# Gate-row products of the output weights and sums of two scans: from GpSimd to VectorE

## The edit

The gate products of the output weights and the sums of the two scan directions are issued on VectorE in both units. The copies of the edge states in unit 1, the tiny reciprocal roots and the DMA issues stay on GpSimd. The product after each sum is planned for the same time as before.

```diff
--- before.py
+++ after.py
@@ -698,12 +698,6 @@
                     S.wait_ge(pool, "wo", (0, mc))
                 S.wait_ge(pool, "wo", (0, KC - 1))
             S.then_inc(pool.dma_start(out=GAb[:], in_=mods_d[which(u):which(u) + 1, 2 * D:3 * D].to_broadcast([128, D])), "m_ga", u, by=16)
-            yield PT[(u, "out", 0)] - 32
-            S.wait_ge(pool, "w_out", u)
-            S.wait_ge(pool, "m_ga", u)
-            for mc in range(KC):
-                S.then_inc(pool.tensor_tensor(out=w_out[:, mc, :], in0=w_out[:, mc, :], in1=GAb[:], op=ALU.mult), "wo", (u, mc))
-                yield PT[(u, "out", 0)] - 30 + 3 * mc
             for hb in range(2):
                 yield within((u, "out", hb * 4 + 3), 1) + 3.5
                 rsq(1, hb)
@@ -723,17 +717,15 @@
                     S.wait_ge(eng, f"x1o{tl // 2}", 0)
 
         def pool_rg(u, ch):
-            yield PT[(u, "rg", ch, 1, 1)] + 19.5
+            if u == 0:
+                return
+            yield PT[(u, "rg", ch, 1, 1)] + 18
             for dr in range(2):
                 S.wait_ge(pool, "rg_dve", ("scan", u, ch, dr))
                 if u == 1:
                     edge = rq[ring(u, ch, dr)][:].rearrange("p (r x) -> p r x", r=4)[:, :, 255 if dr == 0 else 0]
                     S.then_inc(pool.tensor_copy(out=rnn_o[:].rearrange("p (r d c) -> p r d c", r=4, d=2)[:, :, dr, ch], in_=edge),
                                "rnn_c", (ch, dr))
-            if u == 1:
-                S.wait_ge(pool, "rnn_c", (ch, 1))
-            r0, r1 = ring(u, ch, 0), ring(u, ch, 1)
-            S.then_inc(pool.tensor_tensor(out=rq[r0][:], in0=rq[r0][:], in1=rq[r1][:], op=ALU.add), "rg_sum", (u, ch))
 
         def pe_unit():
             xfree = [None, None]
@@ -1130,6 +1122,14 @@
                         S.then_inc(dve.tensor_tensor(out=rt[2 * i + part][:], in0=psX[XB[(u, "pj", key, hb)]][:], in1=tab[:, tok],
                                                      op=ALU.mult), "rope", (name, hb, part))
 
+        def dve_wo(u):
+            yield PT[(u, "out", 0)] - 32
+            S.wait_ge(dve, "w_out", u)
+            S.wait_ge(dve, "m_ga", u)
+            for mc in range(KC):
+                S.then_inc(dve.tensor_tensor(out=w_out[:, mc, :], in0=w_out[:, mc, :], in1=GAb[:], op=ALU.mult), "wo", (u, mc))
+                yield PT[(u, "out", 0)] - 30 + 3 * mc
+
         def dve_out(u):
             for hb in range(2):
                 for i in range(4):
@@ -1206,8 +1206,13 @@
                     way = slice(None) if dr == 0 else slice(None, None, -1)
                     S.then_inc(dve.tensor_tensor_scan(out=rq[r][:, way], data0=ra[r][:, way], data1=ri[r][:, way], initial=init,
                                                       op0=ALU.mult, op1=ALU.add), "rg_dve", ("scan", u, ch, dr))
-                yield PT[(u, "rg", ch, 1, 1)] + 22
-                S.wait_ge(dve, "rg_sum", (u, ch))
+                yield PT[(u, "rg", ch, 1, 1)] + (18 if u == 0 else 20)
+                S.wait_ge(dve, "rg_dve", ("scan", u, ch, 1))
+                if u == 1:
+                    S.wait_ge(dve, "rnn_c", (ch, 1))
+                S.then_inc(dve.tensor_tensor(out=rq[r0][:], in0=rq[r0][:], in1=rq[ring(u, ch, 1)][:], op=ALU.add), "rg_dve", ("sum", u, ch))
+                yield PT[(u, "rg", ch, 1, 1)] + (20 if u == 0 else 22)
+                S.wait_ge(dve, "rg_dve", ("sum", u, ch))
                 S.wait_ge(dve, "gy", (u, ch, 1))
                 if u == 1:
                     S.wait_ge(dve, "omm", (0, 7, 1))
@@ -1800,7 +1805,7 @@
             act_experts()
 
         def dve_program():
-            interleave(dve_mods(), *[f(u) for u in (0, 1) for f in (dve_main, dve_out, dve_norm2, dve_att)],
+            interleave(dve_mods(), *[f(u) for u in (0, 1) for f in (dve_main, dve_wo, dve_out, dve_norm2, dve_att)],
                        *[dve_rg(u, ch) for u in (0, 1) for ch in range(4)], dve_wk(),
                        timed(dve_route(0), T_ROUTE, ROUTE0))
             dve_experts()
```

## The computation

```python
def rglru_mixer(xr, yg, ...):
    hf = rglru_direction(xr, ..., h0_f, False)
    hb = rglru_direction(xr, ..., h0_b, True)
    o = ((hf + hb) * jax.nn.gelu(yg.astype(jnp.float32))).astype(xr.dtype)
    return o, hf[:, -1], hb[:, 0]

def trunk_layer(x, mods, lw, attend, h0_f, h0_b):
    sh1, sc1, ga1, sh2, sc2, ga2 = mods
    h = modulated_norm(x, g_mix, sh1, sc1)
    q, k, v, xr, yg = mixer_inputs(h, w_in, conv_w, conv_b)
    o_att = attend(q, k, v, attn_sink)
    o_rnn, hf, hb = rglru_mixer(xr, yg, ...)
    mix = jnp.concatenate([o_att, o_rnn.astype(o_att.dtype)], axis=-1)
    x = x + ga1 * jnp.einsum('bsm,md->bsd', mix, w_out)
    h2 = modulated_norm(x, g_ffn, sh2, sc2)
    x = x + ga2 * peer(h2, pq, psk, pu, pv)
    return x, k, v, hf, hb
```

## Where the time went without the edit

| | |
|---|---|
| measured time | 3034.39 us, median of 3 (3027.2 to 3310.66) |
| profiled execution | 3046.49 us, span of its slowest core 3045.5 us |
| TensorE busy | 2597.7 us, 85% |
| VectorE busy | 1911.3 us, 63% |
| ScalarE busy | 979.9 us, 32% |
| GpSimd busy | 249.5 us, 8% |
| chain that ended last | TensorE 63%, DMA 14%, VectorE 13%, issue 6%, ScalarE 2% |

### One profiled run, no edit

The page is one execution under the profiler, slowest core; times in us unless marked ns, Lnnn a source line. Parts: engine busy times, 40 slices in busy tenths (PEclk is TensorE's granted clock), DMA queues, the critical chain, the costliest instruction groups (busy, mean ns, idle before and its releaser), DMA issues.

```text
span 3045.5 us, 44768 instructions; the slowest of 8 cores (3022.5 to 3045.5 us)
## 1 busy us (share of the span) xinstructions
PE 2597.7 (85%) x13305; PEld 1236.7 (41%) x13305; DVE 1911.3 (63%) x5550; ACT 979.9 (32%) x1602; POOL 249.5 (8%) x357
## 2 busy tenths in 40 slices
PE   6777772764456899998899999999999999999997
PEld 2322241422224344444434445544444554444443
DVE  0153220698987578987458899847789983433334
ACT  2335432354535112433211144421124442211111
POOL 0222130211210000000000000000000000000000
PEclk8998776986568999999999999999999999999998
DMA  8989999698833977899977567876656787766662
GB/s 234 152 130 183 160 151 184 119 112 125 145 111 161 248 214 208 236 246 242 226 212 215 165 203 235 263 226 213 198 170 211 242 256 228 234 193 189 201 187 90
DMA packets 247642, 587.53 MB, mean 193 GB/s; under 512 B 14896, under 2 KB 148688, under 8 KB 217840
## 3 DMA queue, kind: packets, MB, share of 16 engines
q1 hardware_dynamic: 207840, 415.47, 46.7%
q0 software_dynamic: 39568, 169.20, 29.4%
HBM read 560.30 MB, written 158.37 MB: 236 GB/s over the span
## 4 chain that ended last, share of the span: by engine, by line
PE 63%; DMA 14%; DVE 13%; issue 6%; ACT 2%; SPq 1%; POOL 0%; another core or an unknown queue 0%; DVEq 0%; ACTq 0%; POOLq 0%
PE pp_psX L1519 24%; PE pp_psY L1530 24%; PE pp_psW L1508 3%; PE pp_psS L1486 2%; DMA sb_wk<-wk_scr 2%; PE pp_psX L772 2%; DMA sb_U<-u_scr 2%; PE pp_psW L523 2%; DMA sb_U<-peer_ut 2%; DMA sb_wqT<-w_qT 2%; PE pp_psX L756 1%; DMA x_scr<-sb_xo 1%; DVE sb_hotB L1723 1%; DMA sb_wr<-w_in 1%; PE pp_psX L801 1%
## 5 line engine op out<-in xcount | busy, mean ns | idle before, releaser
L1519 PE MATMUL pp_psX<-sb_h2T,sb_U 128*128 128x512 bf16 x4096 | 975.9, 381 | 52.9 <-DMA sb_U<-u_scr 49.8
L1530 PE MATMUL pp_psY<-sb_V,sb_P 128*128 128x512 bf16 x4096 | 967.7, 379 | 10.8 <-DVE sb_acc L1748 9.8
L1573 ACT ACTIVATE sb_gl<-pp_psX 128x512 bf16<-128x512 f32 x512 | 305.0, 597 | 1183.9 <-PE pp_psX L1519 1168.8
L1519 PEld LDWEIGHTS pp_psX<-sb_h2T,sb_U 128*128 128x128 bf16 x4096 | 393.1, 98 | 499.6 <-issue 67.6
L1530 PEld LDWEIGHTS pp_psY<-sb_V,sb_P 128*128 128x128 bf16 x4096 | 392.3, 98 | 453.8 <-issue 20.6
L1735 DVE TENSOR_TENSOR sb_P<-sb_gl,sb_Wc 128x512 bf16<-128x512 bf16 x512 | 216.2, 422 | 474.1 <-ACT sb_gl L1573 306.6
L1748 DVE TENSOR_TENSOR sb_acc<-pp_psY,sb_acc 128x512 f32<-128x512 f32 x480 | 329.5, 686 | 155.4 <-PE pp_psY L1530 152.5
L1565 ACT ACTIVATE sb_Wst<-pp_psW 128x512 bf16<-128x512 f32 x512 | 300.5, 596 | 312.7 <-PE pp_psW L1508 295.0
L1508 PE MATMUL pp_psW<-sb_hotA,sb_hotB 128*128 128x128 bf16 x2048 | 209.8, 229 | 21.5 <-DVE sb_hotB L1726 12.7
L1508 PEld LDWEIGHTS pp_psW<-sb_hotA,sb_hotB 128*128 128x128 bf16 x2048 | 160.9, 102 | 136.3 <-issue 46.1
L1723 DVE TENSOR_TENSOR sb_hotB<-sb_iota,sb_ijgT 128x1024 bf16<-128x1024 bf16 x256 | 184.1, 719 | 23.7 <-PE pp_psW L1508 23.4
(11 more groups left out here) (181 smaller groups left out, 2177.6 us busy)
## 6 DMA issues: line engine op xcount, KB each, us to landing
sb_U<-u_scr SPq DMA_DIRECT2D x240, 512.0 KB, 6.3
sb_V<-v_scr SPq DMA_DIRECT2D x120, 1024.0 KB, 6.8
gate_scr<-sb_Wst POOLq DMA_DIRECT2D x64, 1024.0 KB, 9.5
sb_Wc<-gate_scr SPq DMA_DIRECT2D x64, 1024.0 KB, 12.0
sb_wm<-w_mod SPq DMA_DIRECT2D x24, 1024.0 KB, 12.9
u_scr<-peer_ut POOLq DMA_DIRECT2D x48, 512.0 KB, 31.0
v_scr<-peer_vt POOLq DMA_DIRECT2D x48, 512.0 KB, 33.0
sb_wk<-wk_scr SPq DMA_DIRECT2D x16, 1024.0 KB, 12.2
```

Source lines behind the costliest of these rows:

```text
L1519: mm = pe.matmul(psX[n % 2][:], lhsT=U[n // 2 % NU][:, n % 2, kc, :], rhs=h2T[g % 2][:, kc, :], start=(kc == 0), stop=(kc == KC - 1))
L1530: mm = pe.matmul(psY[n % 2], lhsT=P[ch % 2][:, b, k * 128:(k + 1) * 128], rhs=V[(2 * ch + half) % 3][:, b, :], start=(b == 0), stop=(b == ...
L1573: S.then_inc(act.activation(out=gl[n % 3][:], in_=psX[n % 2][:], func=AF.Gelu_apprx_tanh), "gelu", n)
```

## Forecast, written ahead of the run

VectorE was taken to set the pace in unit 1 with the first routing: about 20 us of stalls go and 14.6 us of work comes, some 5 us less, so 3034 us becomes 3029 us; range 3014 to 3048.

## On the chip

Change in run time: -0.39%.

The kernel after takes 0.9961 of the time of the kernel before, 95% interval 0.9942 to 0.9980: about 12 us of 3034 us less (interval 6 to 18 us). The medians of all 17 runs each are 3027.6 us after and 3048.29 us before; they hold some runs in which one half of the chip was disturbed, so the ratio, which leaves these out, is the number to go by. The profiled execution of after took 3033.09 us, and its slowest core is core 6.

What follows compares the result with a forecast made beforehand.

Steps and rivals of the forecast that it cites:

- VectorE paces the stretch of unit 1: In unit 1 with the first routing beside it, VectorE sets the pace, busy 86.87 and then 90.47 of 100 us.
- About 20 us of stalls go: Over 630 to 960 us, VectorE's one-hot operations lose about 16 us beside GpSimd's tile work, longer bf16 operations say 4 us.
- Moved work costs 1.22 us a piece, 14.6 us in unit 1: In unit 1, eight gate products and four sums added to VectorE cost 12 x 1.22 = 14.6 us.
- some 5 us less on VectorE, all in one stretch that it paces: In unit 1, about 20 us of stalls go and 14.6 us of work comes; kernel time falls by 5 us.
- No weight for unit 0: In unit 0 VectorE is mostly idle, so work moved there counts neither way.
- The slower side: VectorE waits for output weights' load or, in unit 1, GpSimd's edge-state copies: 3055 us; chance of over 2% slower 0.02.
- The class of the stalled operations: VectorE's bf16 operations stand still while GpSimd works on tiles; one comparison of 0.68 us alone took 6.16 us.

## Looking back

### Why the prediction had the sign right and less than half of the size

The forecast was 3029 us from 3034 us, 5 us less; about 12 us were measured, a ratio of 0.9961 (0.9942 to 0.9980).

**The main cause of the outcome is that GpSimd's tile work held VectorE still.** Beside GpSimd's products a VectorE operation of 0.68 us took up to 6.16 us on the slowest core. With unit 1's eight products taken off GpSimd and given to nobody, unit 1's attention stretch (first score matmul to first output matmul) went from 170.7 to 153.3 us, 17.4 us for 18.9 us of GpSimd's busy time. With the change made and the same eight products added on GpSimd again, on a tile that nobody reads, it went from 156.1 back to 170.8 us, and the whole kernel from a ratio of 0.9961 to one of 0.9985 (0.9961 to 1.0010; the intervals overlap, and the stretch is what shows it).

**VectorE paces the stretch of unit 1: right.** It was busy for 152 of 170.7 us before and 143.6 of 156.1 us after, and the stretch followed it.

**About 20 us of stalls go: right.** The 94 one-hot operations of the stretch fell from 82.3 to 64.2 us, 18.1 us, and two longer operations gave another 1.5 us: 19.6 us in the stretch alone.

**Moved work costs 1.22 us a piece, 14.6 us in unit 1: right in size.** The trace after has 1.21 us for product and sum. Ten of the twelve lie in the stretch (12.1 us), so busy time should fall by 19.6 - 12.1 = 7.5 us there, and it fell by 8.4 us.

**The step that failed: "some 5 us less on VectorE, all in one stretch that it paces", taken as the change of the time.** The stretch shrank by 14.6 us, and the kernel by about 12 us. The sum of busy times was nearly right, 8.4 us less in the stretch; but VectorE also idled there, for 18.3 us before and 12.3 us after, and the forecast left that out. Two things shortened it.

Some 3 us are one wait, some 38 us into the stretch, for a one-hot buffer that TensorE gives back only after a write of the gate matrix has landed. In the kernels before and after, and in all the variants that were run, it was there on every core on which the write landed over 35 us into the stretch, and as long as the landing was late: 5.9 us where it landed at 41.1 us, 1.2 us at 36.4 us, none at 33.4 us. Its median was 3.6 us before and 0.5 us after. The moved work of the stretch comes after it, and of two kernels on one chip the one that has the change up to there landed the write at 37.1 us and the one that has not at 37.7 us. So this part may be luck; no run shows that the change causes it. Without this wait the stretch went from 166.6 to 155.5 us, 11.1 us less.

The other 2.7 us (11.1 less 8.4) are idle time that is gone elsewhere in the stretch. Added work partly fills such waits, as another pair of kernels shows: eight products on VectorE, 8.9 us of busy time, made the stretch only 6.5 us longer than with the products left out (159.8 and 153.3 us; 7.0 us without the wait for the gate matrix). A stall, on the other hand, was paid in full: the products put back on GpSimd raised VectorE's busy time by 13.7 us and the stretch by 14.7 us (13.5 us without that wait). With the sums alone moved, the stretch was 6.6 us shorter, 3.0 us without that wait, where their stalls less their work come to 1.7 us.

**No weight for unit 0: right, as far as the intervals reach (some 6 us).** With the change in unit 1 alone the ratio was 0.9955 (0.9934 to 0.9976), no worse than that of the full change.

**The slower side, waits of VectorE for the weights' load or for GpSimd's copies: it did not come.** In the stretch VectorE's waits after are for TensorE (7.0 us on the slowest core) and for its own results, and on none of the eight cores does the trace show an idle VectorE just before a moved product or sum.

**The class of the stalled operations was named wrongly.** The prediction said that VectorE's bf16 operations stand still. During a sum on GpSimd before the change, a bf16 result whose tile input lies in PSUM took its usual time, and the next operation, with two inputs in SBUF, was drawn out from 2.28 to 3.74 us. The timeline, GpSimd and then VectorE:

```profile
843.39 2.35 POOL L736 TENSOR_TENSOR sb_rq<-sb_rq 128x1024 f32<-128x1024 f32 x1
...
843.80 0.42 DVE L1236 TENSOR_TENSOR sb_otok<-pp_psS,sb_den 128x256 bf16<-128x256 f32 x1 [0.17 <-DVE sb_den L1230]
844.14 3.74 DVE L1690 TENSOR_TENSOR sb_eq<-sb_eq,sb_i16b 128x4096 bf16<-128x4096 bf16 x1
```

And beside a memset on GpSimd, which reads nothing, a one-hot comparison took 0.69 us. The Trainium skill, "SBUF — State Buffer", section "Who interferes with whom", has this rule: "A DVE instruction with two SBUF inputs contends with a GpSimd instruction that reads SBUF, not with one that only writes it". This case's trace agrees in all three cases.

Nor are the stalled ones all bf16, or all with two tile inputs: on all eight cores before, an f32 operation with one tile input and two factors per row, which takes 0.81 us undisturbed, took 2.40 us beside a sum on GpSimd. GpSimd, then VectorE:

```profile
638.50 2.34 POOL L736 TENSOR_TENSOR sb_rq<-sb_rq 128x1024 f32<-128x1024 f32 x1
...
638.99 2.40 DVE L1171 TENSOR_SCALAR sb_xc<-sb_xr,sb_fvec 128x1024 f32<-128x1024 f32 x1
```

### What to carry to other kernels

When VectorE sets the pace, price tile work on GpSimd by what it does to VectorE's operations on SBUF tiles, those that read two of them above all, not by GpSimd's own low busy share: compare the mean of one form in the groups with its undisturbed time, and look in the timeline at what GpSimd did in the long ones. Where the excess is above what the work would cost on VectorE (here 17.4 us for products that cost 6.5 us there), move it; and do not count added work as time one for one if the engine that gets it also waits in that stage. Before a shorter stretch is put down to a change, look at its waits core by core: here one of them moved by 3 us with the landing of a DMA.

### What was unexpected of the hardware

A stalled operation can wait through several of GpSimd's: the comparison of 6.16 us that began at 805.53 us lasted through the end of one product, a DMA issue and two more products (GpSimd, then VectorE, before):

```profile
804.21 2.15 POOL L705 TENSOR_TENSOR sb_hm<-sb_hm,sb_GAb 128x1024 bf16<-128x1024 bf16 x1
806.31 0.58 POOL L628 DMA_DIRECT2D u_scr<-peer_ut  x1
806.90 4.23 POOL L705 TENSOR_TENSOR sb_hm<-sb_hm,sb_GAb 128x1024 bf16<-128x1024 bf16 x2
...
805.53 6.16 DVE L1723 TENSOR_TENSOR sb_hotB<-sb_iota,sb_ijgT 128x1024 bf16<-128x1024 bf16 x1
```

Elsewhere both engines were slowed: three one-hot operations in a row took 2.62, 2.62 and 2.75 us, while the two of GpSimd's products beside the first two took 6.14 us where 4.2 us is usual. The timeline before, GpSimd and then VectorE:

```profile
846.28 6.14 POOL L705 TENSOR_TENSOR sb_hm<-sb_hm,sb_GAb 128x1024 bf16<-128x1024 bf16 x2
...
847.81 2.62 DVE L1723 TENSOR_TENSOR sb_hotB<-sb_iota,sb_ijgT 128x1024 bf16<-128x1024 bf16 x1
850.35 2.62 DVE L1724 TENSOR_TENSOR sb_hotA<-sb_iota,sb_ijgT 128x1024 bf16<-128x1024 bf16 x1
852.89 2.75 DVE L1726 TENSOR_TENSOR sb_hotB<-sb_hotB,sb_ijgT 128x1024 bf16<-128x1024 bf16 x1
```

The f32 sum of 1,024 columns took 2346 ns on GpSimd (mean of the two in the stretch before) and 1214 ns on VectorE, a factor of 1.93. The Trainium skill, "GPSIMD Engine Reference", section "3.1 Elementwise — side-by-side cycle accounting", states a factor of 1.96 for an f32 add of 2,048 columns; this case's trace agrees.
